# A decoder layer with 16384 single-neuron experts: names by two heads, four score buffers, stage beginnings in another order, gates kept by groups of experts

## The chip, the cores and the metric

The kernel runs on one core of a Trainium2 chip. Times are device microseconds of that core. TensorE is PE, VectorE DVE, ScalarE ACT, GpSimd POOL, and SyncE, which issues most transfers, SP. A transfer is cut into packets and spread over 16 DMA engines.

## The reference

One layer on 1024 tokens of width 1024 (float32): a projection, two kinds of attention side by side, a layer norm, and a feed-forward part that picks 16 of 16384 experts for each of 8 heads.

```python
proj = h @ w_in                                    # 1024 x 2816
rq, rk, rv, rg, sq, sk, sv = jnp.split(proj, splits, axis=-1)
# rotary on rq, rk, sq, sk
y_ret = silu(rg) * head_group_norm(retention(rq, rk, rv)) * ret_gn_w
y_swa = sliding_window_attention(sq, sk, sv, swa_sinks)
h = layer_norm(ALPHA * h + concat([y_ret, y_swa]) @ w_out, ...)

q = (h @ w_pq).reshape(T, 8, 2, 128)
s = einsum('thpd,hpkd->thpk', q, sub_keys)         # two lists of 128 scores
s1, i1 = top_k(s[:, :, 0], 16); s2, i2 = top_k(s[:, :, 1], 16)
cand = s1[..., :, None] + s2[..., None, :]         # 256 pairs
top_s, pos = top_k(cand, 16)
idx = take(i1 * 128 + i2, pos); g = softmax(top_s)
a = gelu(einsum('cd,ced->ce', h, u_tab[idx])) * g
y = einsum('ce,ced->cd', a, v_tab[idx])
out = layer_norm(ALPHA * h + y, ln2_w, ln2_b)
```

## The kernel before

Every float32 product is made of three matmuls in a reduced format: an operand is split into a high part (`_hi`, by ACT) and the rest (`_lo`, by POOL or DVE), and PE adds hi·hi, lo·hi and hi·lo. The program has five stages with a barrier between them. In each, every engine has its own list of instructions, and semaphores order them. No scheduler takes part; the order is that of the code.

`project` (PE from 11 to 266 us) multiplies x by `w_in`: 6 chunks of columns by 8 blocks of 128 tokens, 48 tiles, each over 8 slices k of the inner dimension, three matmuls per slice, with four PSUM banks `pp`. SP loads the rotary tables `rope`, then for each k a slice of x (all 1024 tokens) and of w. ACT makes `x_hi`, `w_hi`; POOL `w_lo` (L204); DVE `x_lo` (L227). The results go to memory as `proj`.

`attend` (269 to 527 us) goes through the tokens in 8 chunks. Its SP list begins with the identity, the first rows of `proj` (`load_qk`, L361), five constants (L403, the last is `sinks`) and `load_v`. PE begins with transposes (L430).

`score` (533 to 739 us) computes the scores of all heads and stores them. For token blocks 0 and 1 DVE also picks the top 16 there.

`experts_in` (744 to 1950 us) multiplies all tokens by the whole table `u`, 128 tiles of 128 experts, into `z`, a table of experts by tokens. 16 tiles make a block s = 0 to 7. A tile has two halves, `z_first` and `z_rest`, which ACT copies to one of two buffers `z_sb` and stores from its own queue (L1213). From s = 2 on PE also makes the gates: in 32 steps per block, DVE compares the picked indices with a row of numbers (`hot`, L1308), ACT scales (`hot_g`), PE multiplies (`g_ps`), and ACT collects the result in `g_sb`: for 128 first halves of an index as partitions, 128 second halves and 32 tokens. After 8 steps ACT stores it (L1197). Some tokens do not go this way: POOL gathers rows of `u` and DVE makes their dot products (L1320). DVE also picks the top 16 for block s + 2 while s is at most 5: `side` and `pairs` per head, `decode` (L765 to L772) per four heads, `names` (L780 to L786) per two heads. What a turn of four slots does is told by `top_piece`; pieces 6 and 7 hold `decode` and `names`. SP loads, in one list, the scores for this into two buffers `s_in` (L1093) and the tiles `u_raw` (L1098); a buffer of scores is loaded again when DVE has taken it.

`experts_out` (1956 to 3042 us) goes through 32 groups r of four tiles: z and gates come back, gelu and gate are applied, and PE multiplies by the table `v`. `load_z` (L1489) loads z and gates of one group; `load_v` and `load_h` load the rest. Gates lie in memory as [24 blocks of 32 tokens, 128, 128, 32], so a group reads 3072 pieces of 512 B.

Of the kernel before, what the change touches and what calls it, by code (L numbers as in the profile page):

```python
# [6 lines left out]
F32 = mybir.dt.float32  # L7
# [6 lines left out]
P = 128  # L14
# [82 lines left out]
def project(nc, d):  # L97
# [4 lines left out]
    OUT = 3  # L102
    with ExitStack() as ctx:
        sb, bank, sem = memory(nc, ctx)
        x_raw = sb("x_raw", [P, KT, T])
# [13 lines left out]
        rope_here = sem("rope_here")  # L119
# [6 lines left out]
        spent = [*x_here, *w_here, rope_here, x_his, x_los, w_his, w_los, tile_done, res_act, res_dve, *stored, own]  # L126
# [7 lines left out]
        with nc.Block() as block:  # L134

            @block.sync
            def _(sp):
                sp.dma_start(rope[:], d["rope"]).then_inc(rope_here, 16)
                sp.dma_start(rope64[:], d["rope64"]).then_inc(rope_here, 16)
                for k in range(KT):  # L140
                    sp.dma_start(x_raw[:, k], d["xT"][:, k]).then_inc(x_here[k], 16)
                    sp.dma_start(w_raw[:, k], d["w_in"][:, k, 0:512]).then_inc(w_here[k], 16)
                for n, (c, tb) in enumerate(tiles):
                    if tb == 0 and c + 1 < len(chunks):
                        _, c0, w = chunks[c + 1]
                        for k in range(KT):
# [5 lines left out]
                                 res[:, n % OUT, 0:w]).then_inc(stored[n % OUT], 16)  # L152
                for i in range(OUT):
                    sp.wait_ge(stored[i], 16 * len(range(i, len(tiles), OUT)))

            @block.tensor
            def _(pe):
                for n, (c, tb) in enumerate(tiles):
                    w = chunks[c][2]
                    if n >= NB:  # L160
                        pe.wait_ge(*finished(n - NB))
                    for k in range(KT):
                        if tb == 0:
                            if c == 0:
                                pe.wait_ge(x_los, k + 1)
                            pe.wait_ge(w_los, c * KT + k + 1)
                        xh = x_hi[:, k, tb * P:(tb + 1) * P]
                        xl = x_lo[:, k, tb * P:(tb + 1) * P]
                        wh, wl = w_hi[:, c % 2, k, 0:w], w_lo[:, c % 2, k, 0:w]
                        o = ps[n % NB][:, 0:w]  # L170
                        nc.tensor.matmul(o, xh, wh, start=(k == 0), stop=False)
                        nc.tensor.matmul(o, xh, wl, start=False, stop=False)
                        last = nc.tensor.matmul(o, xl, wh, start=False, stop=(k == KT - 1))
                    last.then_inc(tile_done, 1)

            @block.scalar
            def _(act):
# [7 lines left out]
                for k in range(KT):  # L185
                    act.wait_ge(x_here[k], 16)
# [1645 lines left out]
```

## Time and profile before

| what | value |
|---|---|
| time, median of 3 runs | 3040.84 us (3037.55 to 3043.04) |
| profiled execution | 3044.0 us, span 3042.1 us |
| TensorE busy | 2836.2 us, 93% of the span |
| VectorE busy | 2315.9 us, 76% |
| ScalarE busy | 1172.3 us, 39% |
| GpSimd busy | 1167.8 us, 38% |
| DMA packets | 310474, 744.35 MB |

Busy shares are averages over stages with different limits: VectorE is nearly full in `experts_in` and not in `score`. What an edit is worth is read from the stage that it stands in, and there from the wait that ends last.

### The profile page before, as it was taken

To read this page: it belongs to the slowest core of one execution; us is meant where nothing else is said; L and a number is where in the kernel's file an instruction comes from. 1 tells how busy PE (TensorE), PEld (TensorE's weight loads), DVE (VectorE), ACT (ScalarE), POOL (GpSimd) and SP (SyncE) were. 2 spreads that over 40 slices of the span, in tenths; PEclk is the share of its full clock that TensorE was granted. 3 is DMA by queue.
4 is the path that set the end of the run, shared out by engine and by line. 5 is a ranking of instruction groups with operands and counts; after the bars stand their busy time and mean duration, and the time that the engine had idled before them with its cause. 6 is when DMAs were issued, how large, how long until landed. Compare 5 with 4: busy or idle time off the path is not lost. (4 is left out here: it accounts for less than half of the span.)

```text
span 3042.1 us, 42759 instructions
## 1 busy us (share of the span) xinstructions
PE 2836.2 (93%) x15866; PEld 2542.9 (84%) x15866; DVE 2315.9 (76%) x4590; ACT 1172.3 (39%) x2215; POOL 1167.8 (38%) x878
## 2 busy tenths in 40 slices
PE   7997898999689999999999999979999999999998
PEld 6886786888689999999999999868888888888886
DVE  4214776375999998989898777378888888888887
ACT  2112232222112466666666767423333333333331
POOL 3222221000466544444445655333333444444431
PEclk9998999999889999999999999989999999999999
DMA  4223321222689777777777999799999999999991
GB/s 163 93 88 129 105 87 70 81 73 83 217 278 302 267 262 259 270 262 262 265 261 270 361 371 362 268 321 315 333 329 314 325 335 312 326 337 310 331 324 70
DMA packets 310474, 744.35 MB, mean 245 GB/s; under 512 B 22416, under 2 KB 136464, under 8 KB 307088
## 3 DMA queue, kind: packets, MB, share of 16 engines
q0 software_dynamic: 92160, 335.59, 30.8%
q1 hardware_dynamic: 189968, 307.74, 30.3%
q10 hardware_dynamic: 28160, 98.58, 8.1%
q8 instruction: 113, 1.85, 0.2%
q14 instruction: 73, 0.60, 0.1%
HBM read 623.33 MB, written 118.49 MB: 244 GB/s over the span
## 5 line engine op out<-in xcount | busy, mean ns | idle before, releaser
L1529 PE MATMUL y_ps<-v_hi,a_hi 128*128 128x512 f32 x1536 | 600.6, 391 | 25.4 <-DVE a_lo L1671 18.7
L1530 PE MATMUL y_ps<-v_lo,a_hi 128*128 128x512 f32 x1536 | 600.0, 391 | 0.0
L1531 PE MATMUL y_ps<-v_hi,a_lo 128*128 128x512 f32 x1536 | 599.8, 391 | 0.0
L823 POOL TENSOR_TENSOR u_lo<-u_raw,u_hi 128x1024 fp32r<-128x1024 f32 x128 | 308.0, 2406 | 612.9 <-ACT u_hi L819 612.6
L1139 PE MATMUL z_first<-hT_hi,u_hi 128*128 128x384 f32 x1024 | 360.5, 352 | 49.7 <-POOL u_lo L823 44.7
L1599 POOL DMA_INDIRECT v_rows<-in_v,room x176 | 235.6, 1339 | 340.4 <-DVE y L1654 323.4
L1529 PEld LDWEIGHTS y_ps<-v_hi,a_hi 128*128 128x128 f32 x1536 | 289.9, 189 | 86.8 <-DVE a_lo L1671 19.3
L1140 PE MATMUL z_first<-hT_lo,u_hi 128*128 128x384 f32 x1024 | 350.9, 343 | 0.0
L1141 PE MATMUL z_first<-hT_hi,u_lo 128*128 128x384 f32 x1024 | 350.1, 342 | 0.0
L1530 PEld LDWEIGHTS y_ps<-v_lo,a_hi 128*128 128x128 f32 x1536 | 289.9, 189 | 60.4
L1531 PEld LDWEIGHTS y_ps<-v_hi,a_lo 128*128 128x128 f32 x1536 | 289.8, 189 | 60.5
L1181 ACT ACTIVATE hot_g<-hot,gT 128x128 f32<-128x128 f32 x768 | 244.2, 391 | 142.7 <-DVE hot L1308 125.2
L1139 PE MATMUL z_rest<-hT_hi,u_hi 128*128 128x256 f32 x1024 | 296.7, 290 | 0.0
L1141 PE MATMUL z_rest<-hT_hi,u_lo 128*128 128x256 f32 x1024 | 289.3, 282 | 0.0
L1140 PE MATMUL z_rest<-hT_lo,u_hi 128*128 128x256 f32 x1024 | 289.2, 282 | 0.0
L1654 DVE SCALAR_TENSOR_TENSOR y<-v_rows,a_rows,y 128x1024 f32<-128x1024 f32 x176 | 225.6, 1282 | 58.5 <-DMA v_rows<-in_v,room 54.6
L1308 DVE TENSOR_TENSOR hot<-near,iT 128x1024 f32<-128x1024 f32 x192 | 233.7, 1221 | 43.7 <-PE g_ps L1149 43.2
L1564 ACT ACTIVATE v_hi<-room 128x1024 fp32r<-128x1024 f32 x128 | 135.8, 1061 | 325.9 <-DMA room<-in_v 322.9
L1149 PE MATMUL g_ps<-hot_g,hot 128*128 128x128 f32 x1536 | 210.9, 283 | 50.4 <-ACT hot_g L1181 43.5
L1149 PEld LDWEIGHTS g_ps<-hot_g,hot 128*128 128x128 f32 x1536 | 197.9, 197 | 56.0 <-ACT hot_g L1181 45.8
L1139 PEld LDWEIGHTS z_first<-hT_hi,u_hi 128*128 128x128 f32 x1024 | 200.1, 195 | 51.3 <-POOL u_lo L823 46.1
L1320 DVE CUSTOM_DVE_ANT_0 room<-room,h_ps 128x1024 f32<-128x1024 f32 x161 | 196.3, 1219 | 33.3 <-DMA room<-in_u,room 21.4
(213 smaller groups left out, 6006.0 us busy)
## 6 DMA issues: line engine op xcount, KB each, us to landing
u_raw<-in_uT SPq DMA_DIRECT2D x128, 512.0 KB, 4.4
room<-in_v SPq DMA_DIRECT2D x128, 512.0 KB, 7.0
gates<-g_sb ACTq DMA_DIRECT2D x24, 2048.0 KB, 9.9
z<-z_sb ACTq DMA_DIRECT2D x128, 320.0 KB, 6.3
g_in<-gates SPq DMA_DIRECT2D x16, 1536.0 KB, 18.9
room<-gates SPq DMA_DIRECT2D x15, 1536.0 KB, 18.9
room<-z SPq DMA_DIRECT2D x16, 1280.0 KB, 7.1
z_in<-z SPq DMA_DIRECT2D x16, 1280.0 KB, 8.1
```

What stands on the lines that cost most here:

```text
L823: self.nc.gpsimd.tensor_tensor(self.u_lo[e][:], self.u_raw[e][:], self.u_hi[e][:].bitcast(F32), ALU.subtract).then_inc(self.u_lo_in[e], 1)
L1139: nc.tensor.matmul(o, u_hi[e][:, k], hT_hi[:, k, cols], start=(k == 0), stop=False)
L1140: nc.tensor.matmul(o, u_hi[e][:, k], hT_lo[:, k, cols], start=False, stop=False)
L1141: last = nc.tensor.matmul(o, u_lo[e][:, k], hT_hi[:, k, cols], start=False, stop=(k == KT - 1))
L1149: last = nc.tensor.matmul(g_ps[g][:, t], hot[g][:, 1, t], hot1_g[g][:, t], start=True, stop=True)
L1181: last = nc.scalar.activation(hot1_g[g][:, t], hot[g][:, 0, t], ACT.Copy, scale=gT[:, t0 + t:t0 + t + 1])
L1308: nc.vector.tensor_tensor(hot[g][:], bc(bc(iota_ps, 1, 4), 1, 2), bc(iT[:, :, t0:t0 + 4], 3, NK), ALU.is_equal).then_inc(hot_in[g], 1)
L1529: nc.tensor.matmul(o, ah, v_hi[p][:, i, c], start=(opens(r, s) and i == 0), stop=False)
L1530: nc.tensor.matmul(o, ah, v_lo[p][:, i, c], start=False, stop=False)
L1531: last = nc.tensor.matmul(o, al, v_hi[p][:, i, c], start=False, stop=(closes(r, s) and i == GROUP - 1))
L1599: nc.gpsimd.indirect_dma_start(out=rows_in[i % RING][:], out_offset=None, in_=d["u"] if table == "u" else d["v"].rearrange("a b c -> (a b) ...
L1654: nc.vector.scalar_tensor_tensor(y[:, b], rows_in[i % RING][:], a_rows[:, b, slot:slot + 1], y[:, b], ALU.mult, ALU.add).then_inc(row_used, 1)
```

## The change

It has five parts.

1. `project` loads x in two halves of 512 tokens, the first ahead of the tables, the second behind. PE does the first three tiles together, slice by slice (`WAVE = 3`), and then the rest tile by tile. Near its end SP already loads the identity and the first `proj` rows for `attend`; the buffers for this are made before `project`, by `Ahead`.
2. `decode` works on two heads and not four, `names` directly on its result. It runs four times for a block of tokens. In `score` both follow every second head; before the loop of `experts_in` only the last two heads of the two blocks remain.
3. `s_in` has four buffers.
4. `gates` lies in memory as [32 groups, 128, 24, 4, 32]. A store of `g_sb` becomes, for each partition, 32 pieces of 512 B, where it was one of 16 KB. A group's load is, for each partition, one run of 12 KB.
5. In `experts_out` the second group's z is loaded ahead of the h blocks, and POOL waits for it before its first gathers.

```diff
+                for k in range(KT):
+                    sp.dma_start(x_raw[:, k, 0:HALF], d["xT"][:, k, 0:HALF]).then_inc(x_here[k], 16)
+                    sp.dma_start(w_raw[:, k], d["w_in"][:, k, 0:512]).then_inc(w_here[k], 16)
                 sp.dma_start(rope[:], d["rope"]).then_inc(rope_here, 16)
                 sp.dma_start(rope64[:], d["rope64"]).then_inc(rope_here, 16)
                 for k in range(KT):
-                    sp.dma_start(x_raw[:, k], d["xT"][:, k]).then_inc(x_here[k], 16)
-                    sp.dma_start(w_raw[:, k], d["w_in"][:, k, 0:512]).then_inc(w_here[k], 16)
+                    sp.dma_start(x_raw[:, k, HALF:T], d["xT"][:, k, HALF:T]).then_inc(x_rest_here, 16)
+                sp.dma_start(room.ident[:], d["ident"]).then_inc(room.ident_here, 16)
...
+                    if (c, tb) == (len(chunks) - 1, 4):
+
+                        sp.wait_ge(x_los, 2 * KT)
...
+                for k in range(KT):
+                    for n in range(WAVE):
+                        slice_of(n, k)
+                for n in range(WAVE, len(tiles)):
...
-                sp.dma_start(ident[:], d["ident"]).then_inc(ident_here, 16)
-                load_qk(0)
                 for t, n in ((zeta, "zeta"), (xi, "xi"), (decayT, "decayT"), (masks, "masks"), (sinks, "sinks")):
                     sp.dma_start(t[:], d[n]).then_inc(const_here, 16)
-                load_v(0)
...
-    def decode(self, link, b, half):
+    def decode(self, link, b, two):
...
-        pos = self.pos[:, b % 2, half * PH // 2:(half + 1) * PH // 2]
+        pos = self.pos[:, b % 2, 2 * two:2 * two + 2]
...
-                    if h % 4 == 3:
-                        tk.decode(link, b, h // 4)
-                        for two in range(2):
-                            tk.names(link, b, h // 4 * 2 + two)
+                    if h % 2:
+                        tk.decode(link, b, h // 2)
+                        tk.names(link, b, h // 2)
...
-        s_in = [sb(f"s_in{j}", [P, 2, NK]) for j in range(2)]
+        s_in = [sb(f"s_in{j}", [P, 2, NK]) for j in range(4)]
...
-                            wait(sp, s_taken[j], m)
+                            x = 2 * (m % 2) + j
+                            wait(sp, s_taken[x], m // 2)
...
-                        act.dma_start(d["gates"][chunk(gm)], g_sb[b][:]).then_inc(g_stored[b], 16)
+                        act.dma_start(d["gates"].rearrange("r e c i t -> c e r (i t)")[chunk(gm)],
+                                      g_sb[b][:].rearrange("p (r i) t -> p r (i t)", i=GROUP)).then_inc(g_stored[b], 16)
...
-                    elif n == 6 and q % 2:
-                        tk.decode(link, b, q // 2)
-                        tk.names(link, b, q - 1)
-                    elif n == 7 and q % 2:
+                    elif n == 6:
+                        tk.decode(link, b, q)
+                    elif n == 7:
                         tk.names(link, b, q)
...
-                    tk.decode(link, b, 1)
-                    for two in range(Q // 2, Q):
-                        tk.names(link, b, two)
+                    tk.decode(link, b, Q - 1)
+                    tk.names(link, b, Q - 1)
...
                 load_v(0, first=2)
+                load_z(1)
                 load_h(slice(GB + 1, TB - 1), cycled_here)
-                load_z(1)
...
+                        pool.wait_ge(z_here[1], 32)
...
-                     ("z", (NK, P, ZT)), ("gates", (DT // GT, P, NK, GT))):
+                     ("z", (NK, P, ZT)), ("gates", (NG, P, DT // GT, GROUP, GT))):
```

At the start of `project`, PE's list before goes through one tile after another (`pp0`, `pp1` are PSUM banks):

```order
L171 MATMUL pp0<-w_hi,x_hi 128x512 [waits w_los,x_los]
L172 MATMUL pp0<-w_lo,x_hi 128x512
L173 MATMUL pp0<-w_hi,x_lo 128x512
L171 MATMUL pp0<-w_hi,x_hi 128x512 [waits w_los,x_los]
L172 MATMUL pp0<-w_lo,x_hi 128x512
L173 MATMUL pp0<-w_hi,x_lo 128x512
```

In the changed kernel the same place reads:

```order
L186 MATMUL pp0<-w_hi,x_hi 128x512 [waits w_los,x_los]
L187 MATMUL pp0<-w_lo,x_hi 128x512
L188 MATMUL pp0<-w_hi,x_lo 128x512
L186 MATMUL pp1<-w_hi,x_hi 128x512
L187 MATMUL pp1<-w_lo,x_hi 128x512
L188 MATMUL pp1<-w_hi,x_lo 128x512
L186 MATMUL pp2<-w_hi,x_hi 128x512
L187 MATMUL pp2<-w_lo,x_hi 128x512
L188 MATMUL pp2<-w_hi,x_lo 128x512
L186 MATMUL pp0<-w_hi,x_hi 128x512 [waits w_los,x_los]
```

A slice that has arrived feeds nine matmuls where it fed three.

Where `attend` begins, SP's list before, with the barrier ahead of it (`room` is the buffer of `proj` rows):

```order
L151 DMA proj<-res 128x256 [waits res_dve] x8
L134 UNCONDITIONAL_BRANCH [waits stored2,stored1,stored0]
L354 UNCONDITIONAL_BRANCH [waits barrier_Pool_Activation_PE_DVE_SP_release]
L400 DMA ident<-in_ident 128x128
L361 DMA room<-proj 128x1024
L361 DMA room<-proj 128x640
L403 DMA zeta<-in_zeta 128x4
L403 DMA xi<-in_xi 128x512
```

And in the changed kernel:

```order
L157 DMA proj<-res 128x256 [waits res_dve] x5
L167 DMA room<-proj 128x1024 [waits stored1,stored2,stored0,x_los]
L167 DMA room<-proj 128x640
L167 DMA room<-proj 128x1024
L167 DMA room<-proj 128x128
L157 DMA proj<-res 128x256 [waits res_dve] x3
L136 UNCONDITIONAL_BRANCH [waits stored2,stored1,stored0]
L391 UNCONDITIONAL_BRANCH [waits barrier_Pool_Activation_PE_DVE_SP_release]
L438 DMA zeta<-in_zeta 128x4
L438 DMA xi<-in_xi 128x512
```

The four loads of `proj` rows stand three result stores ahead of the barrier; the constants come first behind it.

In `experts_in`, DVE's list before has this at every second turn, in the slot of piece 6 (`step`, `past`, `ab` are small tables of positions, `found` the picked indices); one more `names` follows in the slot of piece 7:

```order
L768 TENSOR_SCALAR step<-step 128x64
L769 TENSOR_TENSOR ab<-pos,past 128x64 [waits own_dve4]
L770 TENSOR_TENSOR ab<-ab,step 128x64 [waits own_dve4]
L771 TENSOR_TENSOR past<-ab,step 128x64 [waits own_dve4]
L772 TENSOR_TENSOR ab<-ab,past 128x64 [waits own_dve4]
L780 TENSOR_TENSOR room<-ab,places 128x1024 [waits own_dve4]
L784 TENSOR_TENSOR room<-room,top_i 128x512 [waits own_dve4]
L784 TENSOR_TENSOR room<-room,top_i 128x512
L786 TENSOR_REDUCE found<-room 128x2x32 [waits own_dve4]
```

In the changed kernel it has this at every turn, in the slots of pieces 6 and 7:

```order
L802 TENSOR_SCALAR step<-step 128x32
L803 TENSOR_TENSOR ab<-pos,past 128x32 [waits own_dve4]
L804 TENSOR_TENSOR ab<-ab,step 128x32 [waits own_dve4]
L805 TENSOR_TENSOR past<-ab,step 128x32 [waits own_dve4]
L806 TENSOR_TENSOR ab<-ab,past 128x32 [waits own_dve4]
L813 TENSOR_TENSOR room<-ab,places 128x1024 [waits own_dve4]
L817 TENSOR_TENSOR room<-room,top_i 128x512 [waits own_dve4]
L817 TENSOR_TENSOR room<-room,top_i 128x512
L819 TENSOR_REDUCE found<-room 128x2x32 [waits own_dve4]
```

The rows are the same but for the width of the small ones, 32 in place of 64 numbers; they stand there twice as often, and a turn holds one `names` where every second one held two.

## Rows read from the trace of the kernel before

**Rows 1.** waits of PE over the span: total us, times, longest us
```profile
PE z_first L1139 <- POOL u_lo L823: 44.7, 7, 17.2
PE g_ps L1149 <- ACT hot_g L1181: 43.5, 11, 5.4
...
PE pa L430 <- DMA room<-proj: 9.1, 1, 9.1
```

**Rows 2.** stretches: us, busy us of each engine (x instructions), PEclk, DMA share, GB/s
```profile
26.70:32.40 5.70, 5.68 (x13) 4.45 (x14) 3.48 (x4) 1.26 (x2) 5.70 (x5) 1.00 0.15 46
32.40:40.00 7.60, 7.60 (x34) 6.29 (x33) 2.14 (x4) 0.00 (x0) 4.49 (x4) 1.00 0.18 69
...
743.80:1025.70 281.90, 237.24 (x1536) 235.82 (x1536) 264.05 (x779) 63.45 (x101) 155.39 (x113) 0.91 0.76 258
...
1341.70:1498.40 156.70, 146.16 (x1031) 145.45 (x1029) 142.50 (x363) 99.58 (x210) 72.10 (x50) 0.97 0.75 263
1655.20:1800.00 144.80, 142.76 (x1029) 141.67 (x1028) 108.78 (x154) 100.23 (x211) 93.24 (x75) 1.00 0.96 360
1800.00:1949.90 149.90, 144.45 (x1030) 142.38 (x1028) 96.13 (x132) 99.95 (x213) 76.14 (x57) 1.00 0.88 332
2018.50:3000.00 981.50, 981.49 (x4322) 812.49 (x4323) 836.37 (x1015) 310.62 (x451) 392.82 (x309) 1.00 0.91 315
```

**Rows 3.** waits of DVE in a gated block, 1341.7 to 1498.4 us
```profile
DVE hot L1308 <- PE g_ps L1149: 6.7, 6, 4.3
```

**Rows 4.** timeline of the start: start us, us, engine, instruction, idle before
```profile
7.62 1.06 ACT L187 ACTIVATE x_hi<-x_raw 128x1024 fp32r<-128x1024 f32 x1 [5.60 <-DMA x_raw<-in_xT]
...
11.21 0.77 PE L171 MATMUL pp<-w_hi,x_hi 128*128 128x512 f32 x1 [11.21 <-POOL w_lo L204]
...
13.43 0.77 PE L171 MATMUL pp<-w_hi,x_hi 128*128 128x512 f32 x1 [0.60 <-POOL w_lo L204]
```

**Rows 5.** DMA issues in 0 to 12 us: KB each, median us to landing
```profile
rope<-in_rope SPq DMA_DIRECT2D x1, 512.0 KB, 3.5
```

**Rows 6.** timeline where `attend` begins
```profile
272.37 0.43 SPq L403 DMA_DIRECT2D sinks<-in_sinks  x1
...
277.01 0.69 DVE L610 COPY rkT<-pa 128x512 f32<-128x512 f32 x1 [6.86 <-DMA sinks<-in_sinks]
```

**Rows 7.** timeline of DVE in a gated block, at decode and names
```profile
1399.69 0.41 DVE L765 TENSOR_SCALAR step<-pos 128x64 uint32<-128x64 uint32 x1
...
1401.80 1.22 DVE L780 TENSOR_TENSOR room<-ab,places 128x1024 f32<-128x1024 uint32 x1
...
1405.64 3.27 DVE L780 TENSOR_TENSOR room<-ab,places 128x1024 f32<-128x1024 uint32 x1
```

**Rows 8.** the page, part 2: DVE's busy tenths in 40 slices of 76 us
```profile
DVE  4214776375999998989898777378888888888887
```

**Rows 9.** DMA queues, 1974 to 1978 us: packets, MB, share of 16 engines
```profile
q1 hardware_dynamic: 2246, 1.16, 119.0%
```

**Rows 10.** the page, part 6: DMA issues, KB each, median us to landing
```profile
gates<-g_sb ACTq DMA_DIRECT2D x24, 2048.0 KB, 9.9
```

**Rows 11.** DMA queues in block 6, 1655 to 1800 us
```profile
q0 software_dynamic: 8238, 29.97, 55.9%
...
q1 hardware_dynamic: 2274, 8.33, 17.1%
```

**Rows 12.** timeline of ScalarE in block 6
```profile
1734.20 0.33 ACTq L1197 DMA_DIRECT2D gates<-g_sb  x1
...
1734.99 0.33 ACTq L1213 DMA_DIRECT2D z<-z_sb  x1
...
1749.41 0.49 ACT L1210 ACTIVATE z_sb<-z_first 128x384 f32<-128x384 f32 x1 [3.03 <-DMA z<-z_sb]
```

**Rows 13.** waits of ACT over the span
```profile
ACT z_sb L1210 <- DMA z<-z_sb: 10.4, 5, 3.0
```

**Rows 14.** timeline of ScalarE at the change to `experts_out`
```profile
1984.15 1.06 ACT L1564 ACTIVATE v_hi<-room 128x1024 fp32r<-128x1024 f32 x1 [18.65 <-DMA room<-in_v]
```

More of the change, by code:

```diff
@@ L94, in memory, with project @@
     return sb, bank, sem
-def project(nc, d):
+def project(nc, d, room):
     chunks = [("rot", 0, 512), ("rot", 512, 512), ("copy", 1024, 512), ("silu", 1536, 512),
@@ L152, in _ @@
                                  res[:, n % OUT, 0:w]).then_inc(stored[n % OUT], 16)
+                    if (c, tb) == (len(chunks) - 1, 4):
+                        sp.wait_ge(x_los, 2 * KT)
+                        for i in range(OUT):
+                            sp.wait_ge(stored[i], 16 * len(range(i, n - 3, OUT)))
+                        for here, both in ((room.qk_here, (slice(0, 2 * RW), slice(4 * RW, COLS - SKV))),
+                                           (room.v_here0, (slice(2 * RW, 4 * RW), slice(COLS - SKV, COLS)))):
+                            for cols in both:
+                                sp.dma_start(room.pj[:, cols], proj[0][:, cols]).then_inc(here, 16)
                 for i in range(OUT):
@@ L157, in _, with slice_of @@
             def _(pe):
-                for n, (c, tb) in enumerate(tiles):
+                def slice_of(n, k):
+                    c, tb = tiles[n]
                     w = chunks[c][2]
+                    if c == 0 and tb == TB // 2:
+                        pe.wait_ge(x_los, KT + k + 1)
+                    if tb == 0:
+                        if c == 0:
+                            pe.wait_ge(x_los, k + 1)
+                        pe.wait_ge(w_los, c * KT + k + 1)
+                    xh = x_hi[:, k, tb * P:(tb + 1) * P]
+                    xl = x_lo[:, k, tb * P:(tb + 1) * P]
+                    wh, wl = w_hi[:, c % 2, k, 0:w], w_lo[:, c % 2, k, 0:w]
+                    o = ps[n % NB][:, 0:w]
+                    nc.tensor.matmul(o, xh, wh, start=(k == 0), stop=False)
+                    nc.tensor.matmul(o, xh, wl, start=False, stop=False)
+                    last = nc.tensor.matmul(o, xl, wh, start=False, stop=(k == KT - 1))
+                    if k == KT - 1:
+                        last.then_inc(tile_done, 1)
+                for k in range(KT):
+                    for n in range(WAVE):
+                        slice_of(n, k)
+                for n in range(WAVE, len(tiles)):
                     if n >= NB:
@@ L162, in _ @@
                     for k in range(KT):
[L163 to L174, printed above, removed]
+                        slice_of(n, k)
             @block.scalar
@@ L223, in rotate @@
                     return nc.vector.tensor_tensor(o4[:, :, 1], c4[:, :, 1], n4[:, :, 0], ALU.add)
-                for k in range(KT):
-                    v.wait_ge(x_his, k + 1)
-                    nc.vector.tensor_tensor(x_lo[:, k], x_raw[:, k], x_hi[:, k].bitcast(F32),
-                                            ALU.subtract).then_inc(x_los, 1)
+                for half in range(2):
+                    t = slice(half * HALF, half * HALF + HALF)
+                    for k in range(KT):
+                        v.wait_ge(x_his, half * KT + k + 1)
+                        nc.vector.tensor_tensor(x_lo[:, k, t], x_raw[:, k, t], x_hi[:, k, t].bitcast(F32),
+                                                ALU.subtract).then_inc(x_los, 1)
                 v.wait_ge(rope_here, 32)
@@ L291, in attend @@
         sb, bank, sem = memory(nc, ctx)
-        ident = sb("ident", [P, P])
+        ident = room.ident
         decayT, xi = sb("decayT", [P, RH, P]), sb("xi", [P, RH, P])
@@ L1038, in experts_in @@
         z_stored = [sem(f"z_stored{e}") for e in range(2)]
-        s_here = [sem(f"s_here{j}") for j in range(2)]
-        s_taken = [sem(f"s_taken{j}") for j in range(2)]
+        s_here = [sem(f"s_here{j}") for j in range(4)]
+        s_taken = [sem(f"s_taken{j}") for j in range(4)]
         gaps, exps = sem("gaps"), sem("exps4")
@@ L1741, in build @@
 def build(nc, d):
-    spent = project(nc, d)
     with ExitStack() as ctx:
         ahead = Ahead(nc, ctx)
+        spent = project(nc, d, ahead)
         with ExitStack() as inner:
```

71 lines of the change are left out of this document (41 added, 30 removed).

## The prediction

> **What bounds the kernel now.** I read TensorE's waits first, since TensorE is the busiest engine and mostly what it waits for is on the path. The list [rows 1] is short: loads of `u` split too late by POOL (44.7 us), the gate steps `g_ps` waiting for ScalarE's `hot_g` (43.5), and single waits where stages begin. The table of stretches comes next [rows 2]. Three limits follow each other. From the start to 26.7 us PE is fed piece by piece. In `experts_in` up to about 1655 us DVE is the limit: in blocks s = 0, 1 it is busy 264.05 of 281.90 us while PE has work for 237.24, and in a gated block 142.50 of 156.70, with 6.7 us of its own waiting for PE [rows 3]. Blocks 6 and 7 and the whole of `experts_out` after 2018.5 are PE's: 142.76 of 144.80, 981.49 of 981.50. So what frees DVE counts before 1655, and what delays PE by itself counts after. The sum is made against the profiled execution, 3044.0 us (span 3042.1), 3.2 above the median of 3040.84, well inside what runs differ by; I subtract from the median. A difference under 0.2%, 6.1 us, can't be told from none.
>
> **Start of `project` (−15.5).** Now x's first piece reaches ScalarE at 7.62, PE starts at 11.21, and the second slice starts 2.22 us later: each slice's three matmuls wait for POOL's `w_lo`, so that is POOL's pace [rows 4]. Gapless work starts at 26.7; 13 matmuls in the next 5.70 us are 0.44 us each, and from 32.4 34 take 7.60, 0.22 each. These are the paces of 1.2 and 2.4 GHz, though the granted clock reads 1.00 in both rows; the faster one came after 5.7 us without a gap [rows 2]. After the change x comes ahead of 0.75 MB of tables, whose first transfer took 3.5 us from issue to landing [rows 5]; with that price for the smaller x (issue near 0.7) the piece lands by 4.2, against 7.62. From there to PE is now 3.6 us, and half an `x_hi` saves 0.4: PE starts at about 7. A slice now feeds nine matmuls, 9 × 0.43 = 3.8 us, more than POOL's 2.22, so PE runs without gaps from 7 and should reach the faster pace 5 to 6 us later, as it did there, near 12.0, with 12 matmuls done. Before, 34 were done at 32.4 (8 × 3 and ten more). The 22 that remain take 22 × 0.22 = 5.0: the same point is reached at 17.0, 15.4 earlier. The second halves of x (2 MB) land long before tile 4 is due, about 30 us. If the gaps come back at half their size it is −11; if full speed comes at once, −18.
>
> **Start of `attend` (−2.5).** PE waits 9.1 us for the first `proj` rows [rows 1]; those are loaded earlier now. But DVE and POOL wait for the constants: `sinks`, issued at 272.37, landed for DVE at 277.01 [rows 6]. Only three issues of some 0.45 us and the data ahead of it go, so DVE starts 1.5 to 4.5 us earlier, and it sets the first chunk.
>
> **DVE in `experts_in` (+5).** Eight small instructions decode four heads in 1401.80 − 1399.69 = 2.11 us; each handles 64 numbers per partition in about 0.25 us [rows 7]. On 32 numbers it is between half of that and all of it; I take the middle, 0.2, so 1.6 in all (bounds 1.05 and 2.11). Four of them cost 6.4 a block for 4.2: with their starts some +2.7 for each of six blocks, +16 (from 0 to +26). Against that, decode and two names for each of two token blocks leave the stretch before the expert loop for `score`, where DVE is busy between 30 and 70% (slices 8 to 10 of 40) [rows 8]: −8 at the head of a stretch that DVE bounds. Names come as a burst of one (about 4 us) instead of two (10 us with the 3.27 stall of one instruction that otherwise takes 1.22), so PE's longest waits for `hot_g`, up to 5.4 us, split into shorter ones. That recovers DVE's own waiting, 6.7 a block in the row: I take −3 in four blocks, −12. More instructions beside POOL's `u_lo` meet the long form (3.27 for 1.22): +1.5 in six blocks, +9. Together +5, bounds −12 and +19. Four score buffers let SP issue `u` loads earlier in s = 0, 1, but DVE's 264 us of work in that stretch remain, so the 44.7 us move to the first gate waits: nothing.
>
> **Gate stores (+28).** This is the largest term. A store of 2 MB was 128 pieces of 16 KB; now it is 4096 of 512 B, 256 for each of 16 engines. The trace has such pieces only in the loads of gates: 2246 packets of 517 B on average in 4 us [rows 9], 16 × 4 / 2246 = 28.5 ns each, so a store needs 7.3 us alone; now it takes 9.9 in company [rows 10]. In block 6 the other queues take 55.9 + 17.1% of the engines [rows 11]; with small pieces a store gets what is left, 27%: 7.3 / 0.27 = 27 us. In block 7 (share 0.88 in place of 0.96 [rows 2]) about 21, in blocks 2 to 5 (0.75) about 16. ScalarE's z stores stand behind it in the same queue. One now: gate store issued 1734.20, z store 1734.99, and the next use of that z buffer began at 1749.41 after waiting 3.03 [rows 12]; it was due 12.2 us after the gate store. Such waits sum to 10.4 us already [rows 13]. At 27 us the same z would be 14.8 late; where the z store comes later, some 8 us. Two of each in block 6 minus about 2.3 free each time is 36, in block 7 about 13. A stalled PE also stops asking for `u`, which gives the store a larger share: I take half, +24, and +4 for blocks 2 to 5, where DVE mostly covers it. Bounds: +2 (the store takes no longer than now) and +60 (no half, and as much again of what DVE covered). In between I go by the nearest row, the measured 28.5 ns.
>
> The Trainium skill, DMA: Bandwidth & Descriptors, section Specifications, says that transfers of 512 B and above run at line rate. The trace agrees in part: 512 B in 28.5 ns is 18 B/ns; the larger pieces of block 6 (8238 packets, 29.97 MB, 55.9%) [rows 11] make 23 B/ns. The same page, section Queues, rings and completion order, says that an engine serves its queues in turn, a packet of some 9 to 17 descriptors at a time. By that a store would keep its share and land after some 10 to 12 us, and this term would be +2; that is the first rival. No run here has yet shown a 512 B store.
>
> **Change to `experts_out` (−2.5).** Gates come in 12 KB runs, the second group's z ahead of the h blocks, and POOL's first gathers start behind it. ScalarE waited 18.65 us for `v`, until 1984.15 [rows 14], so z and gates are not the last thing awaited there; 0 to −5. Afterwards PE has no gap to give.
>
> Sum: −15.5 − 2.5 + 5 + 28 − 2.5 = +12.5, 3053 us; its own range 3035 to 3075.
>
> **Rivals.**
> *Gate stores hidden (other side).* The store keeps about its 10 us, because small pieces are served several at a time or leave at full rate. The z buffer is due 12.2 us after the gate store; below that landing nothing is added. For it: other queues leave room on average (0.75 in blocks 2 to 5). Against: z waits already happen at 9.9. Then +2 replaces +28: −13.5, 3027 us. It decides as soon as the term is below 15.5.
> *Names smoothed away.* PE's 43.5 us for `hot_g` go for good, not only their shape. For it: the 10 us burst is the longest thing in DVE's queue ahead of `hot`, and it is halved. Against: DVE's 142.50 + 2.7 us a block remain. At best a gated block falls from 156.7 to about 148, −35 in four, and 43.5 less what DVE adds leaves −25 to −35 in place of +5; with the stores at half their +28, about 3005.
> *Small writes dearer than small reads.* At twice 28.5 ns a store needs 14.6 alone and 54 us in block 6, longer than the 36 us between stores: every z store is late. The 36 + 13 at least double: +100, about 3125.
> *No change.* The 20 us won at the beginnings and at `experts_out` are just paid back: the stores cost about +15, not +28 or +2: 3035 to 3047.
>
> **Chances.** Forecast (3047 to 3075) 0.45, hidden stores (3018 to 3034) 0.27, smoothed names 0.06, dear writes 0.08, no visible change 0.14. That is faster 0.34, same 0.15, slower 0.51. The range, 3015 to 3090, leaves out the smoothed names, the dear writes and the far ends.
>
> **What would show it.** Right: PE's first matmul near 7 us, matmuls at 0.22 us spacing from about 12; `attend` begins its DVE work near 3 us after PE's first; DVE still over 90% busy up to block 5; gate stores from issue to landing of 15 us or more; ScalarE's `z_sb` waiting for the z store, tens of us instead of 10.4, most in blocks 6 and 7, and PE waiting there for z's PSUM. Wrong: gate stores landing in some 10 us, which brings 3027; gated blocks under 150 us, which brings the names rival; PE still paced by `w_lo` at the start, which costs 10.

## The result and the profile after

The changed kernel takes 3115.72 us (median of 4 runs, 3114.27 to 3118.23) against 3039.20 for the kernel before in the same comparison: 1.025 times as long, 95% interval 1.0238 to 1.0262. Slower was forecast, 3053 with a range to 3090; the time lies 26 us above that range. The profiled execution took 3118.23, its span is 3116.4. Every time here is the median of a kernel's fast runs: one run of e1_old_gates (7238 us) and one of e9_two_s_in (3229 us) were far slower than the others and are left out, and with the first counted e1's median is the 3046 that later expectations name.

Where the 74.3 us of span came from is read by stage. Block s begins with PE's first matmul of tile 16 s.

| stage | before | after | difference |
|---|---|---|---|
| up to the first block of `experts_in` | 743.8 | 727.9 | −15.9 |
| blocks 0 and 1 | 281.9 | 278.1 | −3.8 |
| blocks 2 to 5 | 629.5 | 678.5 | +49.0 |
| blocks 6 and 7 | 294.7 | 339.2 | +44.5 |
| end of block 7 to the end of the span | 1092.2 | 1092.7 | +0.5 |

The table of stretches of the changed kernel (columns as in [rows 2]: us, busy us of PE, PEld, DVE, ACT, POOL, then PEclk, DMA share, GB/s) for blocks 0 and 1, 3, 6 and 7:

```profile
727.90:1006.00 278.10, 239.45 (x1536) 237.37 (x1536) 259.72 (x803) 63.70 (x101) 154.65 (x113) 0.92 0.78 262
1175.80:1344.50 168.70, 148.52 (x1030) 146.40 (x1029) 148.29 (x380) 98.33 (x210) 71.96 (x50) 0.95 0.74 246
1684.50:1848.70 164.20, 149.21 (x1031) 147.97 (x1029) 109.87 (x155) 100.49 (x211) 94.04 (x76) 0.95 0.94 323
1848.70:2023.70 175.00, 152.56 (x1029) 150.44 (x1028) 96.42 (x131) 99.84 (x213) 74.31 (x56) 0.92 0.81 282
```

Blocks 6 and 7, which had been PE's own, now last 164.2 and 175.0 us with 149.21 and 152.56 of PE work. That work itself is 14.6 us longer than before (142.76 and 144.45 in [rows 2]): the granted clock of these stretches reads 0.95 and 0.92 where it read 1.00. PE's waits over the span, to be read beside [rows 1]:

```profile
PE g_ps L1181 <- ACT hot_g L1213: 98.7, 22, 8.6
PE z_first L1171 <- POOL u_lo L856: 42.2, 10, 15.6
```

The wait for `hot_g` grew from 43.5 to 98.7 us. `hot_g` is made by ACT, so ACT's waits come next:

```profile
ACT hot_g L1213 <- DVE hot L1340: 136.7, 82, 6.5
ACT hot_g L1213 <- issue: 128.0, 18, 11.0
...
ACT u_hi L852 <- issue: 6.6, 1, 6.6
```

"issue" is time in which an engine waits for nothing that the profile shows: ACT lost 128.0 us ahead of `hot_g` that way, 18 times, and the waits of the kernel before have no such group. The wait of `z_sb` for a z store, on which the prediction had built, is gone from the list. The timeline of ACT at one gate store, beside [rows 12]:

```profile
1767.86 0.38 ACTq L1229 DMA_DIRECT2D gates<-g_sb  x1
1768.28 0.39 ACT L1243 ACTIVATE z_sb<-z_rest 128x256 f32<-128x256 f32 x1 [0.51 <-ACT g_sb L1224]
1768.70 8.13 ACTq L1246 DMA_DIRECT2D z<-z_sb  x1
1776.88 1.28 ACT L1213 ACTIVATE hot_g<-hot,gT 128x128 f32<-128x128 f32 x4 [8.21 <-issue]
```

The instruction that issues the z store, usually 0.33 us, took 8.13, and ACT's next work starts when it ends. I call that a hold. PE, without `hot_g`, stood idle for 5.92 us until 1778.21. The next two stretches of six us, in the same columns as above:

```profile
1778.00:1784.00 6.00, 5.79 (x28) 5.79 (x29) 3.53 (x5) 4.45 (x9) 3.55 (x3) 0.52 0.41 109
1784.00:1790.00 6.00, 6.00 (x43) 6.00 (x42) 2.51 (x5) 3.68 (x8) 3.79 (x4) 1.00 0.95 342
```

After the idle time PE works at a granted clock of 0.52, nearly all of it the lower of its two levels (1.2 and 2.4 GHz), and does 28 matmuls in the time in which it then does 43 at 1.00 (those of `z_rest` take 0.41 us each up to 1783.5 and 0.28 from 1783.9 on). So this hold cost PE a wait and some slow work behind it. Over the span 22 z store issues were longer than 0.5 us, the longest 10.9; what they took above 0.33 us sums to 131.0, of which 80.3 lie in blocks 2 to 5 and 50.8 in 6 and 7. They ended 7 to 17 us after the gate store's own issue. The stores landed sooner than the 16 to 27 us that were forecast. The page, part 6, beside [rows 10]:

```profile
gates<-g_sb ACTq DMA_DIRECT2D x24, 2048.0 KB, 13.5
z<-z_sb ACTq DMA_DIRECT2D x128, 320.0 KB, 6.0
```

The start did what was forecast. The timeline, beside [rows 4]:

```profile
3.69 0.63 ACT L214 ACTIVATE x_hi<-room 128x512 fp32r<-128x512 f32 x1 [1.66 <-DMA room<-in_xT]
...
6.45 0.76 PE L186 MATMUL pp<-w_hi,x_hi 128*128 128x512 f32 x1 [6.45 <-POOL w_lo L232]
...
12.13 0.47 PE L187 MATMUL pp<-w_lo,x_hi 128*128 128x512 f32 x1
...
12.44 0.39 PE L188 MATMUL pp<-w_hi,x_lo 128*128 128x512 f32 x1
```

PE begins at 6.45 without a gap behind it, and the matmuls shorten from 0.63 to 0.39 us from 12.1 on. By 32.4 us 96 matmuls have begun where 34 had. In `attend` the constants end the wait, as before ([rows 6]):

```profile
257.16 0.43 SPq L438 DMA_DIRECT2D sinks<-in_sinks  x1
...
261.06 0.69 DVE L644 COPY rkT<-pa 128x512 f32<-128x512 f32 x1 [4.87 <-DMA sinks<-in_sinks]
```

### The profile page after: what moved, and what is told of

Its sections match the earlier page's. It is cut to its first block and busy times, and to the rows that moved or that the text cites. A ratio compares the mean times of both kernels' runs of the same rounds, so it can differ in the third digit from the quotient of the medians.

```text
span 3116.4 us, 42914 instructions
## 1 busy us (share of the span) xinstructions
PE 2864.3 (92%) x15866; PEld 2568.4 (82%) x15866; DVE 2345.9 (75%) x4726; ACT 1164.0 (37%) x2223; POOL 1179.4 (38%) x878
## 5 line engine op out<-in xcount | busy, mean ns | idle before, releaser
L1560 PE MATMUL y_ps<-v_hi,a_hi 128*128 128x512 f32 x1536 | 601.2, 391 | 26.3 <-DVE a_lo L1703 20.0
L1181 PE MATMUL g_ps<-hot_g,hot 128*128 128x128 f32 x1536 | 221.6, 292 | 110.4 <-ACT hot_g L1213 98.7
L1171 PE MATMUL z_rest<-hT_hi,u_hi 128*128 128x256 f32 x1024 | 306.6, 299 | 0.0
L1172 PE MATMUL z_rest<-hT_lo,u_hi 128*128 128x256 f32 x1024 | 297.5, 290 | 0.0
L1173 PE MATMUL z_rest<-hT_hi,u_lo 128*128 128x256 f32 x1024 | 296.8, 290 | 0.0
## 6 DMA issues: line engine op xcount, KB each, us to landing
gates<-g_sb ACTq DMA_DIRECT2D x24, 2048.0 KB, 13.5
```

The source lines that it names most:

```text
L1171: nc.tensor.matmul(o, u_hi[e][:, k], hT_hi[:, k, cols], start=(k == 0), stop=False)
L1172: nc.tensor.matmul(o, u_hi[e][:, k], hT_lo[:, k, cols], start=False, stop=False)
L1173: last = nc.tensor.matmul(o, u_lo[e][:, k], hT_hi[:, k, cols], start=False, stop=(k == KT - 1))
L1181: last = nc.tensor.matmul(g_ps[g][:, t], hot[g][:, 1, t], hot1_g[g][:, t], start=True, stop=True)
L1560: nc.tensor.matmul(o, ah, v_hi[p][:, i, c], start=(opens(r, s) and i == 0), stop=False)
```

## The experiments

Theory H: an issue that stands behind a store of 4096 pieces on its queue holds its engine; ScalarE is held, `hot_g` comes late, PE waits. Rival N: decode and names by two heads lengthen the gated blocks. Rival L: the small pieces cost through the engines' time or late landings, as the prediction had it. Times are medians with the ratio to the kernel before, taken on the same chip in the same comparison.

| run | us | ratio (95%) | blocks 0, 1 | blocks 2 to 5 | blocks 6, 7 |
|---|---|---|---|---|---|
| before | 3037 to 3040 | 1 | 281.9 | 629.5 | 294.7 |
| after | 3115.72 | 1.0250 (1.0238 to 1.0262) | 278.1 | 678.5 | 339.2 |
| e1_old_gates | 3045.32 | 1.0021 (1.0012 to 1.0031) | 278.5 | 652.2 | 293.2 |
| e2_only_gates | 3142.78 | 1.0347 (1.0330 to 1.0365) | 282.1 | 687.9 | 340.7 |
| e3_z_on_sp | 3040.43 | 1.0004 (0.9995 to 1.0014) | 280.9 | 648.0 | 289.3 |
| e4_split_stores | 3066.48 | 1.0079 (1.0061 to 1.0098) | 278.3 | 652.2 | 311.3 |
| e5_1kb | 3060.88 | 1.0080 (1.0055 to 1.0105) | 278.5 | 646.6 | 314.3 |
| e6_names4 | 3022.88 | 0.9950 (0.9936 to 0.9964) | 281.0 | 629.1 | 292.8 |
| e7_two_at_odd | 3036.49 | 0.9988 (0.9979 to 0.9997) | 277.1 | 644.1 | 291.9 |
| e8_best | 3020.17 | 0.9938 (0.9925 to 0.9952) | 278.8 | 626.7 | 291.4 |
| e9_two_s_in | 3025.97 | 0.9950 (0.9938 to 0.9963) | 281.9 | 630.5 | 293.9 |
| e10_wave1 | 3026.20 | 0.9958 (0.9945 to 0.9971) | 280.0 | 628.0 | 292.1 |
| e11_best_new_layout | 3015.87 | 0.9923 (0.9910 to 0.9936) | 278.9 | 625.6 | 290.8 |

**e1_old_gates**: the changed kernel without the new layout.

```diff
-                        act.dma_start(d["gates"].rearrange("r e c i t -> c e r (i t)")[chunk(gm)],
-                                      g_sb[b][:].rearrange("p (r i) t -> p r (i t)", i=GROUP)).then_inc(g_stored[b], 16)
+                        act.dma_start(d["gates"][chunk(gm)], g_sb[b][:]).then_inc(g_stored[b], 16)
...
-                     ("z", (NK, P, ZT)), ("gates", (NG, P, DT // GT, GROUP, GT))):
+                     ("z", (NK, P, ZT)), ("gates", (DT // GT, P, NK, GT))):
```

> The changed kernel with the gates kept in memory as before (24 blocks of 32 tokens; stores of 128 pieces of 16 KB, loads of 512 B pieces), all else as changed. Theory H (a z store issued behind a store of 4096 pieces holds ScalarE until most of the pieces are gone, 131 us in 22 issues): these holds vanish, the six gated blocks fall from 1017.7 us to 924 or below, and the time is about 3020 us, the 15.9 us of the earlier start and 3.8 of blocks 0 and 1 below the kernel before. Rival N (decode and names by two heads lengthen the gated blocks): the blocks stay above 160 us each and the time stays above 3080.

All holds are gone and blocks 6 and 7 are back at 293.2. But the time is 3045, not 3020: blocks 2 to 5 stay at 652.2, 163 us each. So the layout explains some 70 us (3115.72 less 3045.32) of the change's 76.5, and N is not empty: 22.7 us in blocks 2 to 5 go to something else, which the earlier start (16.5) and blocks 0 and 1 (3.4) do not quite pay for. The groups of DVE's lines in block 3 of before:

```profile
L784 DVE TENSOR_TENSOR room<-room,top_i 128x512 f32<-128x512 f32 x8 | 5.2, 688 | 0.1
...
L749 DVE TENSOR_TENSOR room<-top 128x32 f32<-128x32 f32 x8 | 1.6, 202 | 0.0
```

The same lines in block 3 of e1:

```profile
L817 DVE TENSOR_TENSOR room<-room,top_i 128x512 f32<-128x512 f32 x8 | 9.6, 1238 | 0.1
L783 DVE TENSOR_TENSOR room<-top 128x32 f32<-128x32 f32 x8 | 5.2, 648 | 0.0
...
L799 DVE TENSOR_SCALAR step<-pos 128x32 uint32<-128x32 uint32 x4 | 3.4, 862 | 0.0
```

The 128x512 instruction has the same shape and count and went from 688 to 1238 ns on average. It is not slower by itself; some of its instances are stopped. The timeline of e1 at one decode:

```profile
1362.56 2.39 POOL L856 TENSOR_TENSOR u_lo<-u_raw,u_hi 128x1024 fp32r<-128x1024 f32 x1 [3.33 <-ACT u_hi L852]
...
1363.43 1.55 DVE L799 TENSOR_SCALAR step<-pos 128x32 uint32<-128x32 uint32 x1
...
1365.02 0.18 DVE L800 TENSOR_SCALAR step<-step 128x32 uint32<-128x32 uint32 x1
```

The first small instruction of decode takes 1.55 us for 0.18, and ends when POOL's `u_lo` ends (1362.56 + 2.39 = 1364.95 against 1363.43 + 1.55 = 1364.98). I counted DVE's instructions in blocks 2 to 5 that took over 0.5 us more than is usual for their shape: before 16 with 28.3 us, e1 28 with 50.0, and each of them overlaps a `u_lo`. The stretch of blocks 2 to 5, before and in e1 (DVE's busy time is the third number behind the length):

```profile
1025.70:1655.20 629.50, 586.52 (x4109) 583.68 (x4109) 574.03 (x1454) 395.36 (x834) 291.29 (x203) 0.96 0.74 261
1005.80:1658.00 652.20, 595.41 (x4107) 589.10 (x4108) 602.35 (x1518) 393.31 (x834) 287.64 (x203) 0.95 0.71 252
```

DVE's busy time went from 574.03 to 602.35. Of these 28.3 us 21.7 are such stops; the idle time fell by 5.6. The Trainium skill, Advanced Engine Details and Errata, section VectorE Performance Modes, notes that VectorE's second SBUF port is shared with GpSimd, so that GpSimd's instructions and VectorE's two-port ones block each other. The trace agrees that they block each other: of the 28 stopped instructions in e1 the 20 short ones, of some 0.17 us, end 0.03 to 0.06 us after a `u_lo`, and the eight of 0.69 us end 0.55 after it, so the work is done once POOL has finished. Whether all of them use two ports, no run here shows.

**e2_only_gates**: the kernel before with the new layout alone (the reverse of the diff above, applied to before).

> The kernel before with the gates kept by groups of four experts alone (stores of 4096 pieces of 512 B, loads in runs of 12 KB). Theory H: some 20 z store issues of 2 to 10 us, gated blocks 165 to 175 us, time about 3130. Rival N: about 3040 to 3055, and the rest of the 76 us needs the names by two heads as well. Rival L (ScalarE waits for z stores that land late, as the prediction had it): the idle time of ScalarE ahead of its copies into z_sb is put down to the z store, tens of us.

ACT's waits in e2:

```profile
ACT hot_g L1181 <- issue: 119.5, 16, 10.6
...
ACT u_hi L819 <- issue: 6.4, 1, 6.4
...
ACT z_sb L1211 <- DMA z<-z_sb: 1.4, 1, 1.4
```

H holds without any of the other parts: 119.5 + 6.4 us of issue and 1.4 us for a landing. The time, 3143, is even higher than the 3130 expected. The same holds cost more here: 67.3 us of them in blocks 2 to 5 lengthen these by 58.4, while in the changed kernel 80.3 us lengthen them by 26.3 (678.5 against 652.2 in e1). In blocks 6 and 7 the cost is alike, 52.6 us for 46.0 and 50.8 for 46.0.

**e3_z_on_sp**: the new layout stays; z stores leave ACT's queue.

```diff
-                            act.wait_ge(z_read[e], 2 * i + 2)
-                            act.dma_start(d["z"][tile], z_sb[e][:]).then_inc(z_stored[e], 16)
...
+                def store_z(tile):
+                    sp.wait_ge(z_read[tile % 2], 2 * (tile // 2) + 2)
+                    sp.dma_start(d["z"][tile], z_sb[tile % 2][:]).then_inc(z_stored[tile % 2], 16)
...
+                            if 4 * m + 2 * j + e >= 3:
+                                store_z(4 * m + 2 * j + e - 3)
```

> The changed kernel with z stores issued by SP, between its loads of u; gate stores of 4096 pieces stay on ScalarE's queue, with nothing issued behind them but the next gate store some 40 us later. Theory H: ScalarE is no longer held and the time falls to about 3020 to 3035. Rival L' (the engines' time for 4096 small pieces is itself the cost, whoever queues): gated blocks stay near 165 to 170 us and the time above 3090.

The page of e3, part 6, and ACT's timeline at one gate store:

```profile
gates<-g_sb ACTq DMA_DIRECT2D x24, 2048.0 KB, 17.5
z<-z_sb SPq DMA_DIRECT2D x128, 320.0 KB, 6.0
```

```profile
1702.05 0.37 ACTq L1238 DMA_DIRECT2D gates<-g_sb  x1
1702.52 1.06 ACT L852 ACTIVATE u_hi<-u_raw 128x1024 fp32r<-128x1024 f32 x1 [0.55 <-ACT g_sb L1233]
```

ACT goes on 0.47 us after the issue. The same 4096 pieces now need 17.5 us to land, more than in the changed kernel (13.5). In block 6, where the DMA engines are busiest ([rows 2]), the view of DMA queues and issues of e3 has (ScalarE's queue with packets, MB and share of 16 engines, then its gate stores):

```profile
q10 hardware_dynamic: 16399, 8.36, 19.7%
gates<-g_sb ACTq DMA_DIRECT2D x4, 2048.0 KB, 26.9
```

They land after 26.9 us there, and yet blocks 6 and 7 are the shortest of all (289.3). So the pieces cost nothing that anyone waits for, once nothing is issued behind them: H against L. The time, 3040, is above the 3020 to 3035 that was expected, by what e1 showed of N.

**e4_split_stores**: each gate store in seven parts of 512 or 640 pieces, issued in the steps of the next group.

```diff
+                def store_part(gm, part):
+                    b = gm % 2
+                    rs = slice(NG * part // 7, NG * (part + 1) // 7)
...
+                    if gm and n < 7:
+                        if n == 0:
+                            act.wait_ge(g_read[0], 4 * gm)
+                            act.wait_ge(g_read[1], 4 * gm)
+                        store_part(gm - 1, n)
...
-                    elif n == 1:
+                    elif n == 2:
                         for b in range(2):
```

> The changed kernel with each gate store cut into seven of 512 or 640 pieces, issued one at a time in the steps that follow, so the same 4096 pieces go out over some 30 us. Theory H (a later issue is held only while many pieces stand ahead of it in ScalarE's queue): the holds of 2 to 10 us go, 131 us fall below 25, and the time is 3045 to 3060 (the time with the old layout, 3046, plus up to seven further issues of 0.4 us per step group). Rival L' (small pieces cost the engines' time whenever they come): above 3090.

The holds of z stores are gone (one is left, 0.4 us; the seven parts of the last group, issued at once, hold ACT for 6.6) and blocks 2 to 5 are exactly those of e1, 652.2. Blocks 6 and 7 are 18 us longer than in e1: ACT now waits 19.3 us for gate stores to land before it can use their buffer again, as each store begins one group later. Splitting removes one wait and makes another, smaller one; the time misses the expected 3045 to 3060 by 6.

**e5_1kb**: gates by groups of eight experts, so a store has 2048 pieces of 1 KB.

```diff
-                                      g_sb[b][:].rearrange("p (r i) t -> p r (i t)", i=GROUP)).then_inc(g_stored[b], 16)
+                                      g_sb[b][:].rearrange("p (r i) t -> p r (i t)", i=2 * GROUP)).then_inc(g_stored[b], 16)
...
-                     ("z", (NK, P, ZT)), ("gates", (NG, P, DT // GT, GROUP, GT))):
+                     ("z", (NK, P, ZT)), ("gates", (NG // 2, P, DT // GT, 2 * GROUP, GT))):
```

> The changed kernel with gates kept by groups of eight experts: a store is 2048 pieces of 1 KB, a group's load again pieces of 512 B. Theory H with a hold set by the number of pieces: the holds after gate stores end 4 to 6 us after the gate store's issue, where they ended at 7 to 11; those z stores that come 4 us or more later are not held, the sum of holds falls from 131 to 30 or 50 us and the time to about 3050 to 3065. If the hold is set by bytes: 131 us and 3115 as with 512 B.

```profile
1770.75 0.38 ACTq L1229 DMA_DIRECT2D gates<-g_sb  x1
1771.73 0.38 ACT L1243 ACTIVATE z_sb<-z_rest 128x256 f32<-128x256 f32 x1 [1.07 <-PE z_rest L1173]
1772.15 6.49 ACTq L1246 DMA_DIRECT2D z<-z_sb  x1
```

(The timeline of ACT in e5, at the longest but one of its holds.) 13 issues are held, 56.5 us in all where 30 to 50 were expected, and end 3.5 to 8 us after the gate store; the time is 3061, as expected. The bytes are the same, so the hold does not go with bytes; and e4's parts have the same small pieces without a hold until seven are issued at once, so it goes with how many pieces stand ahead. The 34.5 us in blocks 2 to 5 cost nothing there (646.6 against 652.2 in e1). Blocks 6 and 7 lose 21.1 us, for 21.9 of holds, but in the same two blocks ACT also waits for z stores that land late:

```profile
ACT z_sb L1243 <- DMA z<-z_sb: 16.8, 3, 10.1
```

That is the wait on which the prediction had built. It is absent from the changed kernel and is 4.7 us in e1; in e5 its share of the 21.1 can't be told from that of the holds.

**e6_names4**: e1 with decode by four heads and both `names` at every second turn, as before.

```diff
-                    elif n == 6:
-                        tk.decode(link, b, q)
-                    elif n == 7:
+                    elif n == 6 and q % 2:
+                        tk.decode(link, b, q // 2)
+                        tk.names(link, b, q - 1)
+                    elif n == 7 and q % 2:
                         tk.names(link, b, q)
...
```

> The changed kernel with the old gate layout (as the run with that alone, 3046) and with decode and names by four heads as before. Theory N (decode and names by two heads cost DVE 7.6 us per gated block, of which 5.4 are stalls beside POOL's u_lo): blocks 2 to 5 return from 163 to 157 us each, the time falls by 20 to 3022 to 3028, and the stalls of DVE in blocks 2 to 5 from 50 to about 28 us. Rival (the four score buffers or the earlier loads of u cause it): blocks stay at 163 and the time at 3046.

3022.9: blocks 2 to 5 are back at 629.1, with 16 stops that take 28.0 us in all. N is shown, with 23 us.

**e7_two_at_odd**: e1 with two decodes and two names, by two heads each, at every second turn.

```diff
-                    elif n == 6:
+                    elif n == 6 and q % 2:
+                        tk.decode(link, b, q - 1)
+                        tk.names(link, b, q - 1)
+                    elif n == 7 and q % 2:
                         tk.decode(link, b, q)
-                    elif n == 7:
                         tk.names(link, b, q)
```

> As the run with the old gate layout, decode and names still by two heads each, but done two at a time at every second turn, where they stood before. If the doubled count of small instructions costs (4 decodes of 2.2 us for 2 of 1.8): blocks 2 to 5 at 161 to 163, time 3040 to 3046. If where they stand costs, by meeting u_lo more often: blocks at 157 to 160, stalls near 28 us, time 3025 to 3035.

Both halves of N show, and the time is between the two expectations: the stops return to 16 with 29.1 us, DVE's busy time to 584.05 (10.0 above before, most of it for the doubled decodes), but its idle time rises from 55.5 to 60.1, and blocks 2 to 5 take 644.1. So about 15 us of the 23 (644.1 less 629.1) belong to the doubled decodes and the longer bursts that they make, and 8 to spreading them over every turn, which puts more of DVE's instructions beside `u_lo`.

**e9_two_s_in**: e6 with two score buffers (`s_in` as before).

> The run with old gate layout and names by four heads (3022.9), with two score buffers in place of four. The prediction's step (DVE's work in blocks 0 and 1 stays, so four buffers give nothing): 3021 to 3026, blocks 0 and 1 together within 2 us of 281.0. If earlier loads of u count: blocks 0 and 1 longer by 5 us or more.

Blocks 0 and 1 take 281.9 for 281.0. Four buffers give nothing that these runs can tell.

**e10_wave1**: e6 with `WAVE = 1`.

> The same run with WAVE = 1: x still comes in halves ahead of the tables, but PE does the first tile alone, three matmuls per slice. The prediction's step (PE at POOL's pace of 2.2 us per slice for the first tile, and full pace only after that): PE ends project 9 to 12 us later, the time is 3031 to 3036. If the earlier and smaller x alone is what helps: under 3027.

PE ends `project` at 255.69 where e6 ends it at 251.29, 4.4 us later and not 9 to 12; the time is 3026, so the smaller and earlier x gives most of the gain and the wave the rest. The first tile of e10, PE's first matmul of the first, third and fourth slices:

```profile
6.40 0.77 PE L186 MATMUL pp<-w_hi,x_hi 128*128 128x512 f32 x1 [6.40 <-POOL w_lo L232]
...
11.10 0.76 PE L186 MATMUL pp<-w_hi,x_hi 128*128 128x512 f32 x1
...
12.79 0.77 PE L186 MATMUL pp<-w_hi,x_hi 128*128 128x512 f32 x1
```

A slice now comes every 1.69 us, where it was 2.22 in [rows 4]. POOL's list is the same in both, and in both it makes one `w_lo` right behind the other; its timeline before, and in e10:

```profile
11.22 10.93 POOL L204 TENSOR_TENSOR w_lo<-w_raw,w_hi 128x512 fp32r<-128x512 f32 x5 [0.15 <-ACT w_hi L183]
9.24 8.47 POOL L232 TENSOR_TENSOR w_lo<-w_raw,w_hi 128x512 fp32r<-128x512 f32 x5
```

So the pace is POOL's in both, as the prediction has it. The loads were not the limit before: `x_hi`, which waits for them, starts every 1.95 us there (7.62 the first, 21.27 the eighth). What changed is the length of a `w_lo`, some 2.25 us before and 1.73 in e10, and beside it DVE's `x_lo`, of 1024 tokens before and of 512 here. With the other engine idle a `w_lo` takes 1.27 us, an `x_lo` 1.23 or 0.69; the two together are 2.50 and 1.96, each some 0.27 above the pace. The two engines seem to take turns, as DVE and `u_lo` do in e1; no run tests that by itself.

**e8_best** and **e11_best_new_layout**: e6 with z stores on SP, and the same with the new layout.

> The earlier stage beginnings and four score buffers, with old gate layout, names by four heads, and z stores issued by SP. If the parts add: 3024 for the first three, and 4 to 6 less for z stores on SP, as in blocks 6 and 7 of the run with z on SP (289.3 us against 293.2): 3018 to 3022. If SP's list becomes the limit (z stores and u loads wait for each other in blocks 0 and 1): 3024 or more.

> The fastest run (earlier beginnings, names by four heads, z stores from SP; 3020.2) with gates kept by groups of four experts. Theory H (the layout costs only what is held behind its stores on ScalarE's queue): within 3 us of 3020, since nothing stands behind them there. The prediction's T5 (loads in 12 KB runs help the start of experts_out by 2.5): 3017 to 3019. If 4096 pieces cost in other ways: above 3025.

e8 is at 0.9938 of before (3020.17 us, within the 3018 to 3022 expected), e11 at 0.9923 (3015.87, a little under what was expected), the fastest of all; the two intervals overlap, so I don't call the layout a gain. It is no loss there, though its stores land only after 18.0 us (the page of e11, part 6):

```profile
gates<-g_sb ACTq DMA_DIRECT2D x24, 2048.0 KB, 18.0
```

Where e8 has 7.82 us between two runs of PE at the start of `experts_out`, e11 has 4.76 (1952.89 to 1957.66).

## Why the prediction was wrong

**Direction** right, size wrong: +76.5 where +12.5 was forecast.

**Start of `project`** was right. PE's end of `project` moved by 13.9 us (265.6 to 251.7), for −15.5. The 34th matmul is done near 17.0, as worked out, but by 32.4 us there are 62 more than before for 69: until 32.50 PE waits 1.28 us for DVE's `res`, which DVE makes only behind the second halves of `x_lo`. Putting the old pace down to POOL was right too; not foreseen was that POOL's `w_lo` would shorten with DVE's `x_lo` (2.22 to 1.69 us a slice in e10), so that only 4.4 us of the gain need the wave.

**Start of `attend`**: −2.0 for −2.5 (15.9 in all less 13.9), and for the reason given.

**DVE in `experts_in`** was mis-sized: +22.7 in blocks 2 to 5 and −3.8 in 0 and 1, 19 in place of 5, just the upper bound that was named. The doubled decode cost 1.7 to 2.3 us a block (28.3 less 21.7, and e7's 10.0 less 0.8, over four), under the 2.7 said, but the stops beside `u_lo` rose by 21.7 us in four blocks, 5.4 a block, where +1.5 was put, and idle time recovered was 1.4 a block, not 3. The shorter bursts did not shorten PE's waits for `hot_g`: 57.5 us in e1 against 43.5.

**Gate stores** is the step that failed. "ScalarE's z stores stand behind it in the same queue" was right; "At 27 us the same z would be 14.8 late" was not. It took the z store for issued at once and landed late. In fact the z store's issue itself holds ScalarE, 131.0 us in 22 issues, and with it `hot_g` and the copies; in the changed kernel no one waits for a landing (median 13.5 for gates and 6.0 for z). The term is 72.3 us (1017.7 less 945.4 in e1, blocks 2 to 7) for 28, above the bound of 60. The split by block was wrong too: +46.0 in 6 and 7 and +26.3 in 2 to 5, for 24 and 4. Part of it the sum left out altogether: PE's own work in blocks 6 and 7 grew by 14.6 us, at the lower clock behind its waits.

The landing itself the step had nearly right. With ScalarE free (e3) a piece took 27.3 ns (19.7% of 16 engines for 142.0 us, over 16399 packets) for the 28.5 put, and the gate stores landed after 17.1, 26.9 and 17.1 us in blocks 2 to 5, 6 and 7, for 16, 27 and 21. It was the wrong thing to price, since nobody waits for it there. The Trainium skill, DMA: Bandwidth & Descriptors, section Queues, rings and completion order, was cited for turns by packets, from which the prediction took a landing of 10 to 12 us. The 13.5 us of the changed kernel are near that, the 26.9 of e3's block 6 are not; and a rule for landings says nothing of the hold.

The same page of the Trainium skill, section Issuing engines are not separate DMA queues, says that issuing on several engines saves only the time to initiate a transfer, usually small. Here that time was up to 10.9 us, and e3, which moves the z stores to SyncE's queue, gained 75 us.

The trace of before held the row that shows it. SP's timeline there, where `experts_out` begins:

```profile
1957.53 0.43 SPq L1498 DMA_DIRECT2D y<-h  x1
1958.00 0.88 SPq L1488 DMA_DIRECT2D z_in<-z  x1
1958.92 0.93 SPq L1489 DMA_DIRECT2D g_in<-gates  x1
1959.89 16.54 SPq L1498 DMA_DIRECT2D y<-h  x1
```

Behind a load of 3072 pieces of 512 B the same kind of issue, for the h blocks, took 16.54 us; three instructions ahead it took 0.43. I read the landing times of that stretch [rows 9] and not the length of the next issue. In the changed kernel, where that load has 128 runs, the two issues behind it take 1.24 together; in e1, in the same order with 3072 pieces, 10.21.

**Change to `experts_out`**: +0.5 for −2.5, just outside its bounds (0 to −5), by less than can be told from none.

**The rivals.** Hidden stores fell: the stores cost nothing in e3 and e11, but there because ACT issues nothing behind them, and not because they land in 10 us. Smoothed names fell with e6. Small writes dearer than reads was near in size and wrong in mechanism, with 27.3 ns a piece. No change fell with the time.

What stays open: why the same holds cost 58 us in blocks 2 to 5 of e2 and 26 of the changed kernel, where 12 of the 32 us between them are PE's own work, longer by 18.4 us in e2 than before and by 6.6 in the changed kernel than in e1; and what in the queue holds the issuing engine, of which the runs show only that it goes with the number of pieces.

## What to carry to other kernels

A transfer of many small pieces is paid for at the next issue on its queue: look in the trace for how long the issue instruction behind such a transfer takes, and put nothing behind it on an engine that PE waits for. Behind such a wait PE also worked at its lower clock for a while, here some 6 us. When instructions of VectorE are added or moved, count which of them will run beside GpSimd's work on SBUF, because there an instruction of 0.2 us can take over 2. A bundle of edits is worth timing part by part: here +72 and +19 hid −16, and the change with names by four heads as before and z stores moved to SyncE makes 0.9923 of the time before.

## What the runs showed of the hardware that was not expected

- The issue of a transfer, usually 0.33 us, took up to 10.9 us behind a store of 4096 pieces of 512 B, up to 7.1 behind one of 2048 pieces of 1 KB, and at most 0.35 in the kernel before, behind 128 pieces of 16 KB, with the same 2 MB in each.
- A VectorE instruction of 0.18 us took 1.55 beside GpSimd's 128x1024 subtraction and ended with it, within 0.03 us; one of 0.69 us ended 0.55 after such a subtraction. Stopped ones do their work when GpSimd has finished.
- After 5.92 us of idle time behind one hold PE did 28 matmuls in 6 us at a granted clock of 0.52, then 43 in 6 us at 1.00.
- With no z store queued behind it the store of 4096 pieces landed later (17.5 and 18.0 us) than when ScalarE was held (13.5), and the kernel was faster.
